# The last level of a triangular inverse contracts 64 rows in place of 128

### Which function is being tuned?

```python
def step(h, inp):                      # gdn_chunked, one chunk, all heads
    qi, ki, vi, gi, bi = inp
    ...
    kk = jnp.einsum('bhid,bhjd->bhij', ki, ki)
    L = jnp.where(strict, bi[..., :, None] * kk * decay, 0.0)
    eG = jnp.exp(G)[..., None]
    rhs = bi[..., None] * (vi - eG * jnp.einsum('bhid,bhdv->bhiv', ki, h))
    U = lax.linalg.triangular_solve(L + eye, rhs, left_side=True, lower=True,
                                    unit_diagonal=True)
    ...
```

### What was edited?

At the level whose span is 64 in a tile of 128 tokens, the first product takes rows 0 to 63 of both operands and the second rows 64 to 127. The rows left out hold only zeros in one operand. All other levels, and the tile of 32 tokens, keep all rows.

```diff
+                    wide = 2 * SPANS[l] == N
+                    upper, lower = (slice(0, N // 2), slice(N // 2, N)) if wide else (slice(0, N), slice(0, N))
                     for h in range(H):
                         if a:
-                            x = pe.matmul(packed(heads(5)[0:N, h, 0:N // 2], l), ltm[0:N, h, 0:N],
-                                          blocks(xi[0:N, h, 0:N], l, 0), start=True, stop=True)
+                            x = pe.matmul(packed(heads(5)[0:N, h, 0:N // 2], l), ltm[upper, h, 0:N],
+                                          blocks(xi[upper, h, 0:N], l, 0), start=True, stop=True)
...
                         if a:
-                            x = pe.matmul(packed(heads(4)[0:N, h, 0:N // 2], l), new[0:N, h, 0:N],
-                                          blocks(xit[0:N, h, 0:N], l, 1), start=True, stop=True)
+                            x = pe.matmul(packed(heads(4)[0:N, h, 0:N // 2], l), new[lower, h, 0:N],
+                                          blocks(xit[lower, h, 0:N], l, 1), start=True, stop=True)
```

### What does the profiler show before the change?

One profiled execution on the slowest core, in us unless ns is written; L12 is line 12 of the kernel. 1 busy time (PEld: TensorE's weight loads), 2 busy tenths in 40 slices (PEclk: granted clock), 3 DMA queues, 4 the chain that ended last, 5 costly groups with the idle time before them and its releaser, 6 DMA issues. The chain is left out here.

```text
span 3637.4 us, 48600 instructions
## 1 busy us (share of the span) xinstructions
PE 3493.2 (96%) x16521; PEld 2436.6 (67%) x16521; DVE 2075.1 (57%) x4762; ACT 872.4 (24%) x1864; POOL 588.3 (16%) x921
## 2 busy tenths in 40 slices
PE   7999999999999999999888999999998999999997
PEld 4666666666666666666557777777758778778774
DVE  2456555445555544555334656665677666666666
ACT  2222322222332222232202121212123222222222
POOL 1111001111110111101143111111124121121110
PEclk9999999999999999999979999999999999999999
DMA  5012212112222111221343111111133111111111
GB/s 200 14 57 69 69 58 69 42 45 64 69 63 64 57 45 49 69 65 53 98 122 121 46 39 54 41 39 45 48 88 129 46 37 36 47 46 35 38 32 70
DMA packets 207302, 225.15 MB, mean 62 GB/s; under 512 B 12908, under 2 KB 151700, under 8 KB 207203
## 3 DMA queue, kind: packets, MB, share of 16 engines
q1 hardware_dynamic: 207203, 223.90, 20.0%
HBM read 194.19 MB, written 29.67 MB: 62 GB/s over the span
## 5 line engine op out<-in xcount | busy, mean ns | idle before, releaser
L613 PE MATMUL mixer_bank<-arena,hnt 128*128 128x451 f32 x2176 | 923.5, 553 | 12.0 <-DVE yo L1229 9.5
L1829 PE MATMUL mlp_bank<-arena,ws 128*128 128x176 f32 (+1 forms) x3520 | 659.7, 340 | 11.7 <-ACT raw L2009 7.2
L1829 PEld LDWEIGHTS mlp_bank<-arena,ws 128*128 128x128 f32 x3520 | 590.4, 191 | 50.4 <-ACT raw L2009 9.0
L613 PEld LDWEIGHTS mixer_bank<-arena,hnt 128*128 128x128 f32 x2176 | 385.6, 191 | 302.1 <-issue 293.0
L1901 PE MATMUL mlp_bank<-arena 128*128 128x512 f32 x1120 | 493.7, 592 | 0.0
L2271 DVE TENSOR_TENSOR acc<-acc,mlp_bank 128x512 f32<-128x512 f32 x560 | 370.5, 685 | 57.1 <-PE mlp_bank L1901 54.5
L1901 PEld LDWEIGHTS mlp_bank<-arena 128*128 128x128 f32 x1120 | 211.2, 190 | 231.7 <-issue 205.7
L550 POOL TENSOR_TENSOR ex<-dtt,level 128x512 f32<-128x512 f32 (+1 forms) x114 | 143.0, 1255 | 1141.2 <-DVE dtt L1434 739.1
L2238 DVE SCALAR_TENSOR_TENSOR mcv<-raw,cf,mcv 128x512 f32<-128x512 f32 (+2 forms) x440 | 284.7, 664 | 60.9 <-ACT mcv L1982 50.5
L629 PE MATMUL mixer_bank<-wo,th 128*128 128x512 f32 (+1 forms) x544 | 266.3, 614 | 4.6 <-DMA wo<-in_w_out_dram 4.4
L1829 PE MATMUL mlp_bank<-arena 128*128 128x176 f32 (+1 forms) x1320 | 254.9, 343 | 10.6 <-POOL ident_mlp L2145 9.7
(11 more groups left out here) (323 smaller groups left out, 4164.4 us busy)
## 6 DMA issues: line engine op xcount, KB each, us to landing
wo<-in_w_out_dram SPq DMA_DIRECT2D x272, 256.0 KB, 2.8
arena<-in_w_up_dram SPq DMA_DIRECT2D x44, 512.0 KB, 5.1
wu<-in_w_up_dram SPq DMA_DIRECT2D x44, 512.0 KB, 5.1
arena<-in_w_down_dram SPq DMA_DIRECT2D x44, 512.0 KB, 4.3
arena<-in_w_in_dram SPq DMA_DIRECT2D x8, 1804.0 KB, 17.0
xt<-in_x_prompt_dram SPq DMA_DIRECT2D x16, 512.0 KB, 3.5
xr<-in_x_prompt_dram SPq DMA_DIRECT2D x16, 512.0 KB, 3.6
resid<-yo SPq DMA_DIRECT2D x16, 512.0 KB, 3.4
```

The lines of the kernel that those rows point to most:

```text
L613: x = pe.matmul(bank[ring(g)][0:N, 0:GW], hnt[:, k, 0:N], w[:, k, g * GW:(g + 1) * GW], start=(k == 0), stop=(k == KT - 1))
L1829: x = pe.matmul(out[:, 0:N], left[:, k, :], xb[:, slot, k, g * N:(g + 1) * N], start=first and k == 0, stop=k == HK - 1, skip_group_check= ...
```

### How long did it take before?

| What | Value |
|---|---|
| Time, median of three runs | 3634.63 us (3632.16 to 3635.9) |
| The profiled execution's own time | 3639.25 us, span 3637.4 us |
| TensorE matmul, busy | 3493.2 us, 96% of the span |
| TensorE weight load, busy | 2436.6 us, 67% |
| VectorE, ScalarE, GpSimd, busy | 57%, 24%, 16% |
| Granted clock from 996.80 to 1102.79 us, about one tile | 1.00; TensorE busy 102.84 of 105.99 us |
| L805, the level products, 128-row records | weight load 192 ns median, matmul 275 ns |
| L705, the attention products, 64-row records | weight load 188 ns median, matmul 272 ns |
| L834, 8 records of 128 rows and 128 columns | start at 1015.71, the next group at 1016.60 us |

### Did it help?

The kernel needs nearly the same time, 0.33% more.

The kernel with 64 rows takes 3649.31 us, the median of six runs (3642.13 to 3650.5), against 3635.76 us for the kernel before beside it (six runs, 3632.16 to 3637.64). The ratio is 1.0033, with a 95% interval of 1.0021 to 1.0046: slower by a third of a per cent.

What follows compares the result with a forecast made beforehand. The prediction took TensorE to set the pace where the change acts. Thirty-two blocks at 0 to 0.25 us gave 0 to +8.0 us; it took +6, hence 3640.5 us, range 3628 to 3648.

Steps and rivals of the forecast that it cites:

- fewer rows bring no speed: In the changed blocks: a 64-row weight load lasts 188 ns against 192, so halving the rows gains nothing.
- the weight load sets the pace: In the float32 matmuls: 64-column records take 105 ns, 128-column ones 112, so the weight load is the limit.
- a difference on TensorE reaches the end nearly whole: After a tile's last level: what follows waits for TensorE, so a difference in these matmuls reaches the end almost whole.
- two halves work side by side: In the attention products: heads alternate between upper and lower half, so two records run together, 16 records in eight steps.
- The size of the loss: Over 32 changed blocks: 0 to 0.25 us each, 0 to +8.0 us in all, taken as +6 us.
- eight steps without the partner: In the changed blocks: one half only, still eight steps; block and projection behind take 2.65 us instead of 2.40, +0.25.
- The rival: In the changed blocks: half-height records alone take 64 ns, 10.4 us less, 3624 us; faster by over 0.2% got 0.13.

### Why the time rose, and where the prediction was right and wrong

**The main cause.** A block of eight 64-row records (four matmuls) between full-height ones costs 0.34 us more than the full-height block that it replaces. The price belongs to going down to 64 rows and back, and the records are no faster for having half the rows. Start to start, the projection ahead of the block goes from 1.57 to 1.66 us, the block from 0.84 to 1.03, the projection behind it from 1.57 to 1.62. Two blocks in each of 16 tiles make 32 x 0.34 = 10.9 us, and over the mixer part the two traces differ by 10.7 us; the measured ratio of 1.0033 (1.0021 to 1.0046) stands for 7.6 to 16.7 us. With only the first product on 64 rows the mixer part was 5.4 us longer, half as much; with that product on 96 rows the time did not change (ratio 0.9997, 0.9988 to 1.0007); with each 64-row block issued twice in a row, the second eight records took 0.89 us and paid no price again.

The trace shows what else differs at these edges. The first weight load of a full-height block runs 0.38 us ahead of its first matmul, beneath the projection before it; the first load of a 64-row block starts only with the block, after 0.66 us in which no weights were loaded. That this missing head start makes the price is argued from the traces alone: in every run the two came together.

**That fewer rows bring no speed** was right. The prediction argued that 64 streamed columns cost hardly less than 128 (105 against 112 ns a record), so that the weight load sets the pace, and that a 64-row load lasts as long as a 128-row one (188 against 192 ns). With the 64-row block issued twice, the added eight records took 0.89 us, 111 ns each. In the kernel before, eight full-height records right behind eight others take the same 0.89 us, so at an even pace 64 streamed columns cost as much as 128, and 64 rows as much as 128. That it is the weight load that sets this pace was not tested, as no run changed the number of weight columns. The Trainium skill, "TensorE: Matmul & The Clock Gate", section "LDWEIGHTS (loading the stationary operand)", says that the load's time follows the columns and not the contracted rows; the trace agrees, with medians of 192 ns for 128 rows and 188 ns for 64.

**That a difference on TensorE reaches the end nearly whole** was right: 5.4 us in the mixer part for one product came out as 3639.27 - 3634.5 = 4.8 us of time (the interval stands for 0.4 to 7.6), and the twice-issued blocks, 28.5 us in the mixer part, as a profiled span of 3670.9 us against the 3642.0 us of the change, 28.9 us more.

**That two halves work side by side** was right, and was read from the attention products alone, whose heads alternate between the halves and between two PSUM banks. With the odd heads of the last level put on the other half and on another bank, eight records took 0.59 us in place of 1.03, and the kernel 3630.77 us, below the 3634.5 us of before (ratio 0.9987, 0.9978 to 0.9997). That kernel leaves out the odd heads' own product, so it shows what such a pairing is worth and not a finished form; and since half and bank changed together, it doesn't show which of the two is needed. What 64 rows offer is a partner in the other half, and the change gave all four heads the same half and the same bank.

**The size of the loss was the step that failed.** The prediction priced a block at 0 to 0.25 us, with 0.25 read from the attention products and the projection behind them (2.65 us against 2.40 for a full-height block and its projection) as a ceiling, and took 6 of the 8.0 us that 32 blocks then make. The term is 0.34 us a block. Two things were missed. The 0.25 is no ceiling but is paid whole: the second 64-row block and the projection behind it took 2.65 us too. And the comparison began at the block's first matmul, and so left out the 0.09 us by which the block starts later after the projection ahead; 32 x 0.09 = 2.9 us, which with the 8.0 makes 10.9. The kernel before already had rows that show this part, at the end of its attention products (L705 and L708 both have 64 rows, and a full-height projection ends just ahead of L705):

```profile
1062.67 0.52 PEld L705 LDWEIGHTS mixer_bank<-qe,ex 64*128 64x128 f32 x8 [0.66 <-issue]
1062.67 0.66 PE L705 MATMUL mixer_bank<-qe,ex 64*128 64x64 f32 x8
1063.11 0.53 PEld L708 LDWEIGHTS mixer_bank<-qka 64*128 64x128 f32 x8
1063.17 0.66 PE L708 MATMUL mixer_bank<-qka 64*128 64x128 f32 x8
```

Behind the full-height projection the loads begin only with the block, after the same 0.66 us without a load; behind another 64-row group they begin 0.06 us ahead. The prediction also put the price on the records ("eight steps without the partner", by the trace 1.03 / 8 = 129 ns each), where it belongs to entering and leaving: repeating the block showed records at 111 ns.

**The forecast as a whole.** It gave 3640.5 us, a range of 3628 to 3648, and "within 0.2%" as a little likelier (0.46) than "slower" (0.41). The time rose by 0.33%. On the 3634.63 us that the prediction started from, the ratio gives 3646.6 us, at the upper edge of the range; the median of the runs after, 3649.31 us, lies just above it. The direction was right, and the amount, +6 us, is little over half of the 10.7 us in the traces. The rival, that a half-height record alone takes 64 ns, is refuted by 111 ns.

**What stays open.** How the 0.34 us divide between the load that doesn't run ahead and whatever else the change of height costs was not separated; the runs show only that the sum is paid once for each group of 64-row matmuls between full-height ones. Nor was a long group of 64-row matmuls by turns tried, or one half with two banks. The part of the measured difference beyond 10.7 us (13.5 between the medians) is within the interval and has no line in the traces: the profiled execution of the change took 3644.03 us, while four of the six took 3649.07 to 3650.5.

### What carries over to other kernels?

Cutting zeros out of a contraction on TensorE saved nothing by itself here: a record of 128 weight columns took 111 ns at an even pace with 64 rows as with 128, and a cut to half the rows made a seam on either side of the group, 0.34 us for both. A longer run in one half spreads that seam over more records but gains nothing over the full height. Cut to 64 rows where neighbouring matmuls can use the other 64 rows and another PSUM bank, as the 0.59 us of the alternating block show; a cut to 96 rows was free and useless here. And price a change of shape from the start of the group ahead to the start of the group behind, since part of the price falls beside the changed matmuls.

### What did the runs show of the hardware that was not expected?

In these traces a weight load did not run ahead of its block where the height changed to or from 64 rows. At 128 rows after 128, and at 96 after 128, the block's first load was 0.38 us ahead; at 64 after 128 it was not ahead at all, in one half or in both by turns. The projection's first load was 0.06 us ahead behind a full-height block, and not ahead behind a 64-row one. Between two 64-row groups, in the attention products of the kernel before, the second group's first load was 0.06 us ahead as well (1063.11 against 1063.17 us). The Trainium skill, "TensorE: Matmul & The Clock Gate", section "The mechanism", says that a load is pulled ahead when its rows don't conflict with those in use or when it goes to the spare weight buffer; the full-height loads here, in the same rows as the running projection, fit the second case, while the 64-row loads behind a 128-row group, 0 us ahead, were not pulled ahead. The same section's narrower rule, that a load overlaps running matmuls only when the row groups differ, isn't borne out by the full-height loads, which ran 0.38 us ahead in the same rows.
